# Two pairs of score products moved into the last projection ahead of the attention heads, with that projection's sigmoid applied later in SBUF

**Profile.** One profiled execution on the slowest core, in us unless ns is written; L12 is line 12 of the kernel. 1 busy time (PEld: TensorE's weight loads), 2 busy tenths in 40 slices (PEclk: granted clock), 3 DMA queues, 4 the chain that ended last, 5 costly groups with the idle time before them and its releaser, 6 DMA issues. The chain is left out here.

```text
span 2137.9 us, 33319 instructions
## 1 busy us (share of the span) xinstructions
PE 2042.9 (96%) x13064; PEld 1794.0 (84%) x13064; DVE 825.0 (39%) x1779; ACT 1070.5 (50%) x2073; POOL 1624.0 (76%) x1292
## 2 busy tenths in 40 slices
PE   8899999997889999999999989999999999899998
PEld 7688999896779899898778857998897788679996
DVE  4432465066541366254323173331341303643321
ACT  3344566453235466544454585544444554765443
POOL 6395898893368588999789617898897797268887
PEclk9899999997999999999999999999999999999999
DMA  8653555561035377555445614555554457235553
GB/s 292 119 178 119 171 184 178 185 198 66 1 118 178 100 245 220 185 177 188 138 148 191 219 41 138 178 183 181 174 192 158 134 185 227 73 108 180 186 178 108
DMA packets 244496, 343.19 MB, mean 161 GB/s; under 512 B 8787, under 2 KB 173747, under 8 KB 244213
## 3 DMA queue, kind: packets, MB, share of 16 engines
q1 hardware_dynamic: 232344, 331.35, 47.1%
q10 hardware_dynamic: 11997, 9.72, 2.4%
HBM read 336.85 MB, written 4.19 MB: 160 GB/s over the span
## 5 line engine op out<-in xcount | busy, mean ns | idle before, releaser
L1452 POOL TENSOR_TENSOR w_lo<-ring,w_hi 128x512 fp32r<-128x512 f32 (+1 forms) x1216 | 1578.8, 1314 | 422.0 <-ACT w_hi L1544 376.6
L1544 ACT ACTIVATE w_hi<-ring 128x512 fp32r<-128x512 f32 (+1 forms) x1216 | 759.0, 630 | 826.8 <-PE bank L755 341.1
L755 PE MATMUL bank<-x_hi,w_hi 128*128 128x256 f32 x2144 | 609.6, 284 | 3.7 <-POOL w_lo L1452 2.9
L758 PE MATMUL bank<-x_lo,w_hi 128*128 128x256 f32 x2144 | 607.2, 283 | 0.0
L759 PE MATMUL bank<-x_hi,w_lo 128*128 128x256 f32 x2144 | 607.1, 283 | 0.0
L755 PEld LDWEIGHTS bank<-x_hi,w_hi 128*128 128x128 f32 x2144 | 412.0, 192 | 7.1 <-POOL w_lo L1452 3.4
L758 PEld LDWEIGHTS bank<-x_lo,w_hi 128*128 128x128 f32 x2144 | 412.2, 192 | 0.3
L759 PEld LDWEIGHTS bank<-x_hi,w_lo 128*128 128x128 f32 x2144 | 412.0, 192 | 0.0
L782 PE MATMUL bank<-w_hi,x_hi 128*128 128x512 f32 (+1 forms) x752 | 302.8, 403 | 21.4 <-POOL w_lo L1452 15.7
L786 PE MATMUL bank<-w_hi,x_lo 128*128 128x512 f32 (+1 forms) x752 | 293.7, 391 | 0.0
L785 PE MATMUL bank<-w_lo,x_hi 128*128 128x512 f32 (+1 forms) x752 | 293.3, 390 | 0.0
(11 more groups left out here) (299 smaller groups left out, 2050.4 us busy)
## 6 DMA issues: line engine op xcount, KB each, us to landing
ring<-in_w_in SPq DMA_DIRECT2D x74, 1024.0 KB, 5.1
ring<-in_ffn_w_up SPq DMA_DIRECT2D x44, 1024.0 KB, 5.1
ring<-in_w_ffn_in SPq DMA_DIRECT2D x44, 1024.0 KB, 5.1
ring<-in_ffn_w_down SPq DMA_DIRECT2D x20, 1024.0 KB, 5.0
ring<-in_w_ffn_out SPq DMA_DIRECT2D x20, 1024.0 KB, 4.9
ring<-in_xattn_wkv SPq DMA_DIRECT2D x16, 1024.0 KB, 5.2
ring<-in_w_o_ret SPq DMA_DIRECT2D x16, 1024.0 KB, 4.8
ring<-in_od_w_in SPq DMA_DIRECT2D x12, 1024.0 KB, 5.2
```

The source lines that it names most:

```text
L755: m = mm(out_, view(w_hi)[:, k, :], x_hi[:, 4 * kh + k, :], start=start, stop=False)
L758: mm(out_, view(w_hi)[:, k, :], x_lo[:, 4 * kh + k, :], start=False, stop=False)
L1452: tt(view(w_lo), src, view(w_hi), ALU.subtract).then_inc(w_lo_ready, 1)
L1544: return A(o, i_, ACT.Copy, **kw)
```

**Starting point.**

| what | value |
|---|---|
| median of three executions | 2140.92 us (2139.42 to 2144.38) |
| profiled execution, its own time | 2139.99 us |
| span of the profiled execution | 2137.9 us |
| mean granted TensorE clock | 0.986 of full speed |
| PE busy | 2042.9 us (96%) |
| PEld busy | 1794.0 us (84%) |
| POOL (GpSimd) busy | 1624.0 us (76%) |
| ACT (ScalarE) busy | 1070.5 us (50%) |
| DVE (VectorE) busy | 825.0 us (39%) |

**Computes.**

```python
proj = rms_norm(x, g) @ w_in            # q_r k_r v_r g_r q_n kv_n gate_n m_a m_b
y_ret = (silu(g_r) * retention(...)) @ w_o_ret
# sparse attention, 16 heads of 64, three branches
pc = masked_softmax(q_n @ kc.T * scale + bias, dc >= 0)      # compressed keys, 15 of them
ps = masked_softmax(q_n @ k_sel.T * scale + bias, ds >= 0)   # 256 keys, all 4 blocks are selected
pw = masked_softmax(q_n @ k_win.T * scale + bias, dw >= 0)   # 256 keys
o_n = g0 * (pc @ vc) + g1 * (ps @ v_sel) + g2 * (pw @ v_win) # g = sigmoid(gate_n)
mixed = (sigmoid(m_a) * y_ret + sigmoid(m_b) * (o_n @ w_o_nsa)) @ w_out
x = x + mixed
x = x + (silu(a) * b) @ w_ffn_out       # a, b from rms_norm(x) @ w_ffn_in
```

**Change tried.** On TensorE, the scores of the first two pairs and the transposes of the compressed probabilities `pc` are issued ahead of the fifth of the eight pieces of `mb1`, no longer after its last. The second pair's scores go to banks 6 and 7, no longer 2 and 3, and the transposes of `pc` to the banks that `vv` used. ScalarE takes the exponentials of these two pairs, copies out the transposes, and then empties `mb1` as a scaled copy; the sigmoid is applied to `xs` in place after the weights of `onsa0` have been rounded. VectorE waits for that ahead of the second half's product. VectorE's own order of work on the pairs stays.

```diff
-        NA = Steps(nsa_act, ["exp"])
+        NA = Steps(nsa_act, ["exp", "gate"])
+        EARLY = 2
...
+            out[1].s_banks = (6, 7)
             return out
...   (TensorE)
-            def heads(hs):
+            def heads(hs, first=0):
                 n = len(hs)
-                for step in range(n + 3):
+                for step in range(first, n + 3):
...
-                token_major(f"{L}mb1", x_parts)
-                pe.wait_ge(*ND.after("pc", i))
-                for t in range(TT):
-                    B.take(pe, ("pcT", L, t), 4 + t)
-                    for q in range(4):
-                        m = tr(bank[4 + t][:, q * P:(q + 1) * P], n_pc[...], ident[:, :])
-                    m.then_inc(full[4 + t], 1)
+                def early_heads():
+
+                    B.wait_emptied(pe, (f"{L}kk", 1))
+                    B.wait_emptied(pe, ("vc", L))
+                    for par in range(2):
+                        B.wait_emptied(pe, ("cs", L, par))
+                    for t in range(TT):
+                        B.wait_emptied(pe, (f"{L}vv", "t", t))
+                    for pair in nsa_heads(i)[:EARLY]:
+                        scores(pair)
+                    pe.wait_ge(*ND.after("pc", i))
+                    for t in range(TT):
+                        b = B.uses[(f"{L}vv", "t", t)][0]
+                        B.take(pe, ("pcT", L, t), b)
+                        for q in range(4):
+                            m = tr(bank[b][:, q * P:(q + 1) * P], n_pc[...], ident[:, :])
+                        m.then_inc(full[b], 1)
+
+                token_major(f"{L}mb1", x_parts, after=early_heads)
                 for t in range(TT):
                     B.wait_emptied(pe, ("pcT", L, t))
...
-                heads(nsa_heads(i))
+                heads(nsa_heads(i), first=EARLY)
...   (ScalarE)
-            def heads(hs):
+            def heads(hs, first=0):
                 n = len(hs)
                 for step in range(n + 2):
-                    if 0 <= step - 1 < n:
+                    if first <= step - 1 < n:
                         exps(hs[step - 1])
...
                 round_weights(f"{L}mb1", HELD - 1)
-                gate_b(1)
+                for pair in nsa_heads(i)[:EARLY]:
+                    exps(pair)
                 for t in range(TT):
                     evacuate(("pcT", L, t), n_pcT[:, :, t * P:(t + 1) * P])
-                heads(nsa_heads(i))
+                for t in range(TT):
+                    evacuate((f"{L}mb1", "t", t), xs[:, t, 512:D], func=ACT.Copy, scale=rstd[:, t:t + 1])
+                heads(nsa_heads(i), first=EARLY)
                 round_weights(f"{L}onsa0")
+                for t in range(TT):
+                    m = A(xs[:, t, 512:D], xs[:, t, 512:D], ACT.Sigmoid)
+                m.then_inc(*NA.mark("gate"))
                 round_weights(f"{L}onsa1")
...   (VectorE)
                 for n in range(2):
+                    if n:
+                        dve.wait_ge(*NA.after("gate", i))
                     for t in range(TT):
```

More of the change, by code:

```diff
@@ L1334, in _ @@
                 token_major(f"{L}vv", x_parts, second_half=compressed_scores)
-                token_major(f"{L}mb1", x_parts)
-                pe.wait_ge(*ND.after("pc", i))
-                for t in range(TT):
-                    B.take(pe, ("pcT", L, t), 4 + t)
-                    for q in range(4):
-                        m = tr(bank[4 + t][:, q * P:(q + 1) * P], n_pc[:, t, 4 * q:4 * q + 4, :].rearrange("p a b -> p (a b)"), ident[:, :])
-                    m.then_inc(full[4 + t], 1)
+                def early_heads():
[12 more added lines that the diff above has]
+                        for q in range(4):
+                            m = tr(bank[b][:, q * P:(q + 1) * P], n_pc[:, t, 4 * q:4 * q + 4, :].rearrange("p a b -> p (a b)"), ident[:, :])
+                        m.then_inc(full[b], 1)
+                token_major(f"{L}mb1", x_parts, after=early_heads)
                 for t in range(TT):
                     B.wait_emptied(pe, ("pcT", L, t))
-                B.wait_emptied(pe, ("vc", L))
                 for t in range(TT):
                     B.wait_emptied(pe, (f"{L}vv", "t", t))
-                B.wait_emptied(pe, (f"{L}kk", 1))
-                heads(nsa_heads(i))
+                heads(nsa_heads(i), first=EARLY)
                 def turn_mix(n):
```

**Effect.** Change in run time: -0.19%.

| | before | changed |
|---|---|---|
| median of 22 executions each | 2144.24 us | 2139.86 us |
| ratio, 95% interval | | 0.9981 (0.9973 to 0.9988) |
| profiled execution: time, span | 2139.99, 2137.9 us | 2144.19, 2142.1 us |
| its granted TensorE clock | 0.986 | 0.981 |

The change makes the kernel faster by 0.19%, about 4.1 us; the two medians differ by 4.38 us. Over 22 executions the kernel before stands at 2144.24 us, 3.3 us above the median of its first three.

What follows compares the result with a forecast made beforehand. TensorE bounds the projections; in the heads the loop over TensorE, VectorE and ScalarE does, none full. Two layers of 3.2 us kept less 0.1 us for the sigmoid give 6.2 us, so 2134.7 us, range 2131.0 to 2138.5.

Steps and rivals of the forecast that it cites:

- the late sigmoid: Behind `onsa0`: 2.65 us more on ScalarE, nearly all covered by GpSimd's stock of pieces; charged 0.1 us per layer.
- the exponentials run in ScalarE's wait: End of `mb1`: first two pairs' maxima, table load and exponentials fit ScalarE's wait, 3.90 us long and growing.
- the first turn, 3.6 us sooner: Start of the heads' loop: TensorE turns the first pair near 1241.4 us instead of 1244.99 us.
- what the loop keeps: Heads' loop: 3.2 us kept of 3.6 us, given the second pair's scaling behind third maxima and ScalarE emptying `mb1`.
- The start of the loop as the place of the gain: Heads: the change acts on the loop's start, where TensorE drains; 3.6 us sooner, 3.2 us kept.
- 2.6 us of TensorE's early work inside `mb1`: In `mb1`: 1.03 us of transposes and 1.58 us of scores move inside, so it ends about 2.6 us later.
- The prediction's way to a slower kernel: Second half of `mb1`: lower clock doubles some 5.5 us, `onsa1` starves 2.65 us; near 2150 us; chance of slower 0.05.

**Why the prediction had the direction right and the gain too large.**

The prediction gave 2134.7 us, 6.2 us or 0.29% below 2140.92 us, with a range up to 2138.5 us. Measured was 2139.86 us, 0.19% (0.12% to 0.27%) below before. Of the 5.2 us between forecast and measurement 3.3 us are the level: over 22 executions the kernel before stands at 2144.24 us. The gain itself was forecast as 6.2 us; the medians lie 4.38 us apart, and between landmarks of the traces, where the terms can be told apart, it is 3.38 us. Of the 2.8 us that are missing, 2.5 us are the start of the loop over the heads and 0.3 us the late sigmoid.

**Main cause of the measured outcome.** The start of the loop over the 16 pairs of heads gets 1.93 us shorter per layer (from the first matmul of `mb1` to the first of `onsa0` 66.26 to 64.33 us, and 65.69 to 63.75 us), because two pairs' scores and maxima and the transposes of `pc` run inside `mb1`, and their exponentials while TensorE works on its second half. It is not more because TensorE then waits 1.43 us for ScalarE's copies of the transposed `pc`, queued behind the exponentials. With only the order on ScalarE altered this was shown twice: the first pair's exponentials ahead of the last weight piece gave 62.91 us, 3.35 us less than before, and the `pc` copies ahead of both pairs' exponentials gave 63.03 us. In both the wait of 1.43 us is gone (in the second TensorE has two shorter ones in its place, 0.33 and 0.57 us in the first layer), and the whole kernel is faster than before by 0.35% and 0.31%.

**The step that failed: that the exponentials run in ScalarE's wait, 3.90 us long and growing, so that TensorE then needs only the third pair's scores.** The wait of ScalarE at the end of `mb1` does not grow. It begins when the eighth weight piece is rounded, and ScalarE may round that only once TensorE has started the fifth. The early scores and transposes stand ahead of the fifth, so they push back both ends of the wait alike. From the end of the rounding to TensorE's last matmul of `mb1` it was 4.55 us before (1233.43 to 1237.98 us) and is 4.57 us after: ScalarE was free at 1242.27 us (1241.64 + 0.63) and TensorE through with `mb1` at 1246.84 us (1248.27 - 1.43). Into it had to go 1.28 us of table load, 3.53 us of exponentials (1243.59 to 1247.12) and 1.05 us of `pc` copies, 5.86 us together; for these copies the prediction's sum had no term. The 1.3 us that don't fit are nearly the whole wait of 1.43 us. What did grow is ScalarE's wait ahead of that last piece, from 0.75 to 3.30 us, and there the order of its queue left the time unused. The prediction had TensorE transpose the first pair's probabilities, the first turn, 3.6 us sooner and took 3.2 us per layer as what the loop keeps. Measured were 2.15 us (18.60 to 16.45 us behind the start of `mb1`) and 1.93 us; with the first pair's exponentials moved into the wait that grew they were 3.60 and 3.35 us.

**The start of the loop as the place of the gain.** Right. In windows of 25 us well inside the loop TensorE is busy 22.56 us before and 22.55 us after; the whole difference has arisen by the second turn (the same for the second pair), which comes 19.19 us behind the start of `mb1` where it came at 21.12 us.

**2.6 us of TensorE's early work inside `mb1`.** Right: the last three matmuls of the eighth piece start 10.75 us behind the first of `mb1` before and 13.32 us after, 2.57 us later.

**The late sigmoid.** The prediction charged 0.1 us per layer. Measured were 0.23 and 0.26 us in the change, and 0.22 and 0.25 us with the late sigmoid alone, though GpSimd stood still for 1.69 us. What the prediction did not weigh is how much the late sigmoid is needed: with the scores early and the sigmoid left in its place the kernel gained only 0.54 and 0.42 us in the stage. A switch of tables cost 1.3 us here: the rounding ahead of it ends at 1242.27 us, the load runs from 1242.30 to 1243.58 us, and the first exponential starts at 1243.59 us. The Trainium skill, "ScalarE: Activation LUTs", section "What ACT_TABLE_LOAD costs", gives about 1283 ns for the load, which agrees with the 1.28 us, and about 2.66 us for a switch with a drain; no drain shows in this trace, and the measurement decides.

**The clock.** The prediction's way to a slower kernel, a lower clock in the second half of `mb1`, did not come about: the granted clock is 1.00 there in both layers (1240.5 to 1247 us and 1837.5 to 1844.5 us).

**What to carry to other kernels.**

When work is moved forward into another engine's idle time, ask what opens that idle time and what closes it: if the moved work stands ahead of both, the gap shifts and does not grow. In an in-order queue put first what the busiest engine waits for next; here one exchange in ScalarE's order was worth 1.19 to 1.51 us per layer, against the 1.93 us of the change itself. And test the halves of a change apart: the late sigmoid alone cost 0.25 us per layer, while with the early scores it took 1.4 to 1.5 us out of the stage, for the same 0.25 us behind it.

**What the hardware showed that was not expected.**

Ahead of the heads, and outside the change, 64 matmuls of 15 columns each (the compressed scores) are followed by the `vv` pieces. From the first of these small matmuls to the start of `mb1` the six profiled kernels took between 10.19 and 12.65 us in twelve passages, by nearly the same program. Busy time in two such stretches, the granted clock third from the right: first the kernel before, first layer, then the kernel with the sigmoid back in place, second layer.

```profile
1213.74:1226.39 12.65, 12.03 (x101) 11.78 (x101) 4.27 (x11) 6.37 (x13) 5.60 (x7) 0.73 0.40 125
```
```profile
1812.76:1822.95 10.19, 8.91 (x102) 8.66 (x101) 4.68 (x11) 6.35 (x13) 5.96 (x7) 1.00 0.42 135
```

In the first the clock fell to its lower level of 1.2 GHz for part of the stretch, in the second it stayed at 2.4 GHz: 2.46 us between them, more than the change brings in a layer. The clock fell in eleven of the twelve passages, which then have a mean granted clock of 0.72 to 0.85. The Trainium skill, "TensorE: Matmul & The Clock Gate", section "What's actually happening", describes a clock gate whose moment of change varies between runs of one kernel; by that, such differences can be chance. The traces agree: in the first layer, where the program up to the start of `mb1` is the same in all six kernels, the stretch took between 11.02 us (the changed kernel) and 12.65 us (the kernel before). Such differences, and others like that of the first 100 us, are why the totals of two profiled executions could not settle a difference of 0.2% here, and the times between landmarks could.
